# The sample tile of the K, V and Q projection: high and low parts side by side in one stationary, two passes for three

**Profile.** How to read it: one execution, slowest core, us unless ns; L and a number is a source line. 1 busy time by engine, 2 the same in 40 slices (tenths; PEclk the granted TensorE clock), 3 DMA queues, 4 the chain that set the end, 5 groups by cost and what they waited for, 6 DMA issues and landing times.

```text
span 1979.7 us, 36613 instructions
## 1 busy us (share of the span) xinstructions
PE 1869.2 (94%) x14058; PEld 1712.9 (87%) x14058; DVE 992.4 (50%) x1668; ACT 638.2 (32%) x1109; POOL 839.2 (42%) x756
## 2 busy tenths in 40 slices
PE   7999988988989999999999998888889999999997
PEld 6999978887879999999997886555559999999997
DVE  4887545555464542541555434555552552452452
ACT  4432333334324321221233322344343331221221
POOL 4455544134455554654672000000026754563556
PEclk9999999999989999999999999999999999999998
DMA  5122310000446323223223232877854322322221
GB/s 141 54 74 75 84 30 22 1 0 0 120 117 173 94 74 87 85 75 96 67 71 109 100 104 69 314 275 261 307 165 114 98 83 74 96 85 74 86 64 52
DMA packets 244819, 201.63 MB, mean 102 GB/s; under 512 B 7573, under 2 KB 217751, under 8 KB 244481
## 3 DMA queue, kind: packets, MB, share of 16 engines
q1 hardware_dynamic: 235556, 170.48, 28.6%
q10 hardware_dynamic: 9164, 29.80, 4.1%
HBM read 187.72 MB, written 12.53 MB: 101 GB/s over the span
## 4 chain that ended last, share of the span: by engine, by line
PE 80%; DVE 7%; ACT 3%; issue 3%; POOL 1%; ACTq 1%; DMA 1%; SPq 0%; DVEq 0%; POOLq 0%
PE PS L687 76%; PE PS L690 4%; DVE f L1349 2%; DVE f L1419 2%; ACT f L1916 2%; ACT f L1919 1%; POOL f L2375 1%; ACTq L2284 1%; DVE f L1346 1%; DMA f<-in_cache_k 1%; ACTq L2282 0%; DVE r L1653 0%; DVE f L1576 0%; DVE f L1795 0%; POOL r L2385 0%
## 5 line engine op out<-in xcount | busy, mean ns | idle before, releaser
L687 PE MATMUL PS<-r,r 128*128 128x288 f32 (+2 forms) x9168 | 1312.0, 304 | 6.5 <-DVE r L1365 2.8
L687 PEld LDWEIGHTS PS<-r,r 128*128 128x128 f32 x9168 | 1261.5, 188 | 39.5 <-DVE r L1365 3.5
L1349 DVE TENSOR_TENSOR f<-PS,f 128x512 f32<-128x512 f32 (+7 forms) x454 | 221.1, 513 | 482.8 <-PE PS L687 472.4
L2538 POOL TENSOR_TENSOR r<-f,r 128x1024 fp32r<-128x1024 f32 x128 | 313.3, 2451 | 297.6 <-ACT r L1919 297.1
L1919 ACT ACTIVATE r<-f 128x1024 fp32r<-128x1024 f32 (+3 forms) x251 | 236.6, 955 | 446.0 <-PE PS L687 351.5
L687 PE MATMUL PS<-f,f 128*32 128x256 f32 (+14 forms) x2124 | 234.8, 377 | 25.6 <-ACT f L1919 10.1
L2375 POOL TENSOR_TENSOR f<-f 128x1 f32<-128x1 f32 (+4 forms) x149 | 103.8, 697 | 309.4 <-PE PS L687 196.2
L690 PE MATMUL PS<-f,f 128*128 128x128 f32 (+7 forms) x1190 | 170.6, 287 | 52.7 <-DVE f L1349 17.5
L1919 ACT ACTIVATE f<-PS 128x512 f32<-128x512 f32 (+3 forms) x212 | 114.3, 558 | 324.7 <-PE PS L690 185.9
L687 PEld LDWEIGHTS PS<-f,f 128*32 128x32 f32 (+4 forms) x2124 | 144.2, 145 | 83.1 <-issue 46.1
L690 PEld LDWEIGHTS PS<-f,f 128*128 128x128 f32 (+7 forms) x1190 | 134.4, 146 | 93.3 <-issue 48.0
(11 more groups left out here) (76 smaller groups left out, 735.6 us busy)
## 6 DMA issues: line engine op xcount, KB each, us to landing
f<-in_f_w_up SPq DMA_DIRECT2D x88, 512.0 KB, 3.9
f<-in_cache_k SPq DMA_DIRECT2D x64, 512.0 KB, 5.6
f<-in_cache_v ACTq DMA_DIRECT2D x56, 512.0 KB, 6.5
f<-in_a_w_in SPq DMA_DIRECT2D x32, 512.0 KB, 4.3
f<-in_f_w_down SPq DMA_DIRECT2D x32, 512.0 KB, 3.8
f<-in_a_w_out SPq DMA_DIRECT2D x16, 512.0 KB, 4.4
f<-in_w_kv SPq DMA_DIRECT2D x8, 1024.0 KB, 5.3
out<-f SPq DMA_DIRECT2D x13, 512.0 KB, 4.6
```

Of the source, the lines that this page charges most:

```text
L687: return nc.tensor.matmul(out, lhsT, rhs, start=start, stop=stop)
L1349: return V.tensor_tensor(out, a, b, op)
L2538: G_.tensor_tensor(upW.lo2[n], upW.raw2[n], upW.hi_f[n], ALU.subtract).then_inc(w_lo, 1)
```

**Starting point.**

- time, median of 3 runs: 1982.74 us (1982.22 to 1989.27)
- span of the profiled execution: 1979.7 us
- instructions: 36613
- PE busy (matmul): 1869.2 us (94%)
- PE weight loads: 1712.9 us (87%), beside the matmuls
- DVE / ACT / GpSimd busy: 992.4 / 638.2 / 839.2 us (50 / 32 / 42%)
- chain that ended last: PE 80%, DVE 7%, ACT 3%, issue 3%

**Reference program.**

```python
def shared_kv(h, pos, kv_norm, w_kv):
    kv = rmsnorm(h, kv_norm) @ w_kv                       # 1024 x 2048
    k = rope(kv[..., :B_QD].reshape(B, L, 2 * B_HEADS, B_DH), pos)
    v = kv[..., B_QD:].reshape(B, L, B_HEADS, B_VD)
    return k, v

def diff_layer(h, k_all, v_all, q_pos, k_pos, w_q, lam_vecs, subln, w_out, lam_init):
    q = rope((h @ w_q).reshape(B, L, 2 * B_HEADS, B_DH), q_pos)   # 1024 x 1024
    ...
    o = diff_attention(q, k_all, v_all, q_pos, k_pos, lam)
```

**Modification.** For the sample tile the stationary holds the high parts of the 64 rows in columns 0 to 63 and their low parts in columns 64 to 127. One pass over the high weights and one over the low weights put high-row products in the upper half of the PSUM bank and low-row products in the lower half, so the sum of the halves has all four products, low by low included. ACT copies the lower half to SBUF (`sample_low`), DVE adds it to the upper half into `tssum` (`sample_sum`), and rotation and V store read `tssum`. The second copy of the high parts, on ACT, is gone, and DVE's copy of the low parts goes to the other tile.

```diff
@@ -303,6 +303,7 @@
         assert o <= O_R
         ident_b, causal_b, new_b = at_b(O_ACC, P), at_b(O_ACC + 64, P), at_b(O_ACC + 128, NS * ST)
         hsq, hrb, sqs = at(O_SQ, SEQ), at(O_RB, SEQ), at(O_NT, H, ST)
+        tslow, tssum = at(O_SQ, 512), at(O_RB, 512)
         ATm = [at(O_S + n * 512, 512) for n in range(2)]
         ytok = [at(O_R + n * D, D) for n in range(NT + 1)]
         gfin = at(O_S, D)
@@ -359,6 +360,7 @@
         s_out = sem("s_out")
         kv_mm, rope_read, rope_done, v_done, kt_tr, kt_ev = (sem(n) for n in (
             "kv_mm", "rope_read", "rope_done", "v_done", "kt_tr", "kt_ev"))
+        ts_low, ts_sum = sem("ts_low"), sem("ts_sum")
         lam_v, lam_e, lam_ok = sem("lam_v"), sem("lam_e"), sem("lam_ok")
         psc, pmx, pex, pam, pat, pae, ppv, poe = (sem(n) for n in (
             "psc", "pmx", "pex", "pam", "pat", "pae", "ppv", "poe"))
@@ -1113,7 +1115,11 @@
                         pe.wait_ge(xl_ready, X_KV + k + 1)
                     hi, lo = kv_hi[h][:, j, :], kv_lo[h][:, j, :]
                     c = slice(t * P, (t + 1) * P)
-                    last = mm3(PS[:, t, :], xh[:, k, c], xl[:, k, c], hi, lo, k == 0, k == KB - 1)
+                    if t < NT:
+                        last = mm3(PS[:, t, :], xh[:, k, c], xl[:, k, c], hi, lo, k == 0, k == KB - 1)
+                    else:
+                        mm(PS[:, t, :], xh[:, k, SEQ:TD], hi, k == 0, False)
+                        last = mm(PS[:, t, :], xh[:, k, SEQ:TD], lo, False, k == KB - 1)
                 return last
 
             for n in range(6):
@@ -1124,7 +1130,7 @@
                         if h == 0 and n == 0 and t in (0, 2, 4):
                             pe.wait_ge(cm_evac, B_DN[0] + 7 + t // 2)
                         if n == 0 and h == 0 and t == NT:
-                            pe.wait_ge(dup, 2)
+                            pe.wait_ge(dup, 1)
                         if h == 0 and n in (1, 2):
                             pe.wait_ge(rope_read, 5 * (n - 1) + t + 1)
                         elif h == 0 and n in (3, 4):
@@ -1368,7 +1374,7 @@
             def double(base):
 
                 dve.wait_ge(xl_ready, base + 8)
-                copy(xl[:, :, T:TD], xl_f[:, :, SEQ:T]).then_inc(dup, 1)
+                copy(xh[:, :, T:TD], xl_f[:, :, SEQ:T]).then_inc(dup, 1)
 
 
             for m in range(KB):
@@ -1750,16 +1756,27 @@
             link(tt(cosr, C[:, C_COS:C_COS + 320].rearrange("p (t d) -> p t d", d=64), bc(rt, 64), ALU.mult))
             link(tt(sinr, C[:, C_SIN:C_SIN + 320].rearrange("p (t d) -> p t d", d=64), bc(rt, 64), ALU.mult))
 
+            def sample_sum(n):
+
+                dve.wait_ge(ts_low, n + 1)
+                if n in (3, 4):
+                    dve.wait_ge(v_done, 5 * (n - 2))
+                tt(tssum[0:ST], PS[0:ST, NT, :], tslow[0:ST], ALU.add).then_inc(ts_sum, 1)
+
             def rope(r, m, t, c):
 
                 rows = P if t < NT else ST
-                ps = PS[0:rows, t, :].rearrange("p (h d) -> p h d", d=64)
+                ps = (PS[:, t, :] if t < NT else tssum[0:ST]).rearrange("p (h d) -> p h d", d=64)
                 cs = bu(cosr[0:rows, t, :], 8)
                 s1 = bu(sinr[0:rows, t, 0:32], 8)
                 s2 = bu(sinr[0:rows, t, 32:64], 8)
                 a3 = ra[0:rows, :].rearrange("p (h d) -> p h d", d=64)
                 b3 = rbb[0:rows, :].rearrange("p (h d) -> p h d", d=64)
-                dve.wait_ge(kv_mm, m + 1)
+                if t < NT:
+                    dve.wait_ge(kv_mm, m + 1)
+                else:
+                    sample_sum(m // 5)
+                    dve.wait_ge(ts_sum, m // 5 + 1)
                 if r:
                     dve.wait_ge(rope_done, r)
                 link(tt(a3, ps, cs, ALU.mult))
@@ -1786,6 +1803,7 @@
                         c = (b0 if b0 < 15 else b0 - 15) * P
                         dve.wait_ge(tr_done, 2 + q)
                         copy(rowsK[b0 // 15][0:TF, c:c + (b1 - b0) * P], PS[0:TF, 7, 0:(b1 - b0) * P]).then_inc(tr_evac, 1)
+                    sample_sum(n)
                     low_kv(2 * n + 3)
 
 
@@ -1941,10 +1959,6 @@
                     copy(xh[:, k, 0:T], hT[:, k, :]).then_inc(xh_ready, 1)
                 else:
                     A.activation(xh[:, k, 0:T], hT[:, k, :], ACT.Copy, scale=gT[:, k, n:n + 1]).then_inc(xh_ready, 1)
-
-            def double(base):
-                act.wait_ge(xh_ready, base + 8)
-                copy(xh[:, :, T:TD], xh_f[:, :, SEQ:T]).then_inc(dup, 1)
 
             def weights(w, n):
 
@@ -2209,7 +2223,6 @@
                         high(m, None)
                         if m in (4, 6):
                             half(m // 2 - 2)
-                    double(X_KV)
 
             def half(n):
                 act.wait_ge(ld_kv[n % 2], 16 * (n // 2 + 1))
@@ -2234,6 +2247,12 @@
                     copy(KTn[:, 4 * c:4 * c + 4, :], src[:, :, 0:ST]).then_inc(kt_ev, 1)
                 else:
                     f(QT[:, 4 * c:4 * c + 4, SEQ:T], src[:, :, 0:ST], ACT.Copy, scale=0.125).then_inc(kt_ev, 1)
+
+            def sample_low(n):
+
+                if n:
+                    act.wait_ge(ts_sum, n)
+                copy(tslow[0:ST], PS[ST:P, NT, :]).then_inc(ts_low, 1)
 
             norm(2, 0, False, 7)
             for n in range(6):
@@ -2248,10 +2267,17 @@
                         rows = P if t < NT else ST
                         act.wait_ge(kv_mm, 5 * n + t + 1)
                         c = slice((n - 2) * 512, (n - 1) * 512)
-                        dst = Vp[:, t, c] if t < NT else Vn[0:ST, c]
-                        A.activation(dst, PS[0:rows, t, :], ACT.Copy, scale=rt[0:rows, t:t + 1]).then_inc(v_done, 1)
+                        if t == NT:
+                            sample_low(n)
+                            act.wait_ge(ts_sum, n + 1)
+                        src, dst = (PS[:, t, :], Vp[:, t, c]) if t < NT else (tssum[0:ST], Vn[0:ST, c])
+                        A.activation(dst, src, ACT.Copy, scale=rt[0:rows, t:t + 1]).then_inc(v_done, 1)
                 else:
-                    for t in range(NT if n == 5 else NT - 1):
+                    last = NT - 1 if n == 5 else NT - 2
+                    for t in range(last + 1):
+                        if t == last:
+                            act.wait_ge(kv_mm, 5 * n + 5)
+                            sample_low(n)
                         turned(5 * (n if n < 2 else n - 2) + t)
                 if 2 * n + 3 < 12:
                     act.wait_ge(kv_mm, 5 * n + 5)
```

**Estimate beforehand.** PE was taken to set the pace in the projection stage: -11.1 us for removed passes plus 1.4 us for copy, addition and hand-overs gave -9.7 us, so 1982.7 became 1973.0 us, 8 times in 10 within 1969.5 to 1976.5 us.

**Effect.** Run time went down by 0.55%.

| | before | after |
|---|---|---|
| time, median of 6 runs each | 1982.48 us (1980.04 to 1989.27) | 1972.78 us (1967.51 to 1975.0) |
| ratio, 95% interval | | 0.9945 (0.9929 to 0.996) |
| span of the profiled execution | 1979.7 us | 1970.9 us |
| instructions | 36613 | 36535 |

A forecast was written before the change was run, and what follows sets the result against it.

The forecast's parts named there:

- The passes: Projection stage, sample tile: one of three passes removed, 48 passes at 0.231 us, saving 11.1 us, all on PE's path.
- Copy and addition in the first five groups: Projection stage, first five column groups: ACT's copy and DVE's addition lie beside PE, no stall expected.
- Copy and addition in the last group: End of sixth group: copy, addition and two hand-overs lie on the path, adding 1.4 us.
- A lead for the value loads: Behind the last product: value loads wait for it alone, gain 1.4 us lead, which may hide some of that cost.
- The strongest way to slower: Projection stage: PE waits in five groups for copy, addition, weights' low part, 20 us, ending near 1993 us; slower 0.03.

**Why the prediction was right.**

The forecast was 1973.0 us, and 1972.78 us was measured. The main cause is that 48 passes left a stage, the projection, in which PE waits only once, 1.9 us: from its first pass to its last product the stage fell from 180.72 to 170.00 us. With the 48 passes gone and neither copy nor addition the kernel took 1971.19 us against 1982.33 us.

**The passes: right in kind, 0.4 us too large.** Forecast: 48 passes at 0.231 us, 11.1 us. Measured: 10.72 us, 0.223 us a pass; against the kernel with three passes and the new steps 10.90 us, 0.227. The forecast took the mean of long pieces of the chain. A 12-pass piece less an 8-pass piece gives (2.78 - 1.87) / 4 = 0.228 us. Other pieces, before and then after, give from 0.208 us (22.19 - 20.53 over 8 passes) to 0.245 us (14.06 - 13.08 over 4):

```profile
1110.15 14.06 PE PS L687 x60
...
1131.05 22.19 PE PS L687 x96
```

```profile
1110.81 13.08 PE PS L689 x56
...
1130.76 20.53 PE PS L689 x88
```

Why the pieces differ is not shown, so a price from one or two of them is uncertain by that much.

The Trainium skill (TensorE: Matmul & The Clock Gate, "Back-to-back issue gap") gives about 216 ns for a warm isolated 512-column matmul and some 131 ns for a sustained stream of weight loads and matmuls. This trace lies at 223 to 231 ns, near the first figure and far from the second.

**Copy and addition in the first five groups: right.** They were forecast to hide beside PE. With and without them the stage takes 170.00 us to its last product, and put into the kernel with three passes they make it 180.90 us against 180.72.

**Copy and addition in the last group: right.** Forecast 1.4 us, from 0.60 + 0.68 and two hand-overs. Measured 1.35 us with three passes (4.20 against 2.85 us from the last product to the end of the last turn), 1.42 us with two (4.43 against 3.01). The second figure is the first plus 0.23 us for a last turn at half clock, less 0.16 us (3.01 against 2.85): without the steps the last rotation of the kernel with two passes has to wait for the rotation ahead of it, a wait that the copy covers. With them left out in the last group alone the stretch is 3.02 us, so that group pays all. ACT's copy took 0.60, DVE's addition 0.69 us.

**A lead for the value loads: wrong.** The forecast said that the value loads wait for the last product alone and might hide some of the 1.4 us. Nothing was credited for it, so the sum didn't suffer. In the trace the first value loads come behind eight loads of keys, on the same queue, which waits for the last turn ahead of them all. The queue's timeline before (start us, us, queue, line, what), and then after:

```profile
1225.64 11.61 SPq L629 DMA_DIRECT2D f<-in_cache_k  x8
1238.02 8.03 SPq L629 DMA_DIRECT2D f<-in_cache_v  x8
```

```profile
1220.81 13.54 SPq L631 DMA_DIRECT2D f<-in_cache_k  x8
1235.12 8.03 SPq L631 DMA_DIRECT2D f<-in_cache_v  x8
```

**The strongest way to slower didn't come.** It wanted PE to wait in five groups for the weights' low part behind copy, addition and rotation. PE's only wait in the stage, 1.9 us for the first rotation, is the same before and after.

**How much of the match is luck.** The mechanism is shown, and the sizes of both terms to within 0.4 us; that the forecast and the median meet within 0.22 us is luck. By the trace the stage gives 9.14 us: 10.72 us up to the last product, less a tail that is 1.58 us longer (4.43 against 2.85), of which 0.23 us is a last turn that ran at half clock (0.70 against 0.47 us). The medians differ by 9.7 us, and code that the change doesn't touch scatters by more than these differ: in five profiles the stage's first pass lies between 1040.25 and 1045.33 us. What stays open is whether the page loop behind the stage gains a little too. From the last turn to the first convolution in the second layer's feed-forward part the two profiles with three passes took 328.6 and 328.3 us, the three with two passes 327.0, 325.9 and 325.4 us, with a granted clock of 0.99 against 1.00 over 260 us of it; that is too few profiles to settle it, and no run was made for it. The medians don't settle it either. Against the kernel before, the changed kernel was 9.70 us faster, the one with two passes and no steps 11.14 us faster and the one with three passes and the steps 1.85 us slower, where their stages give 9.14, 10.56 and 1.53 us; the intervals of the ratios are 6 to 8 us wide.

**What to carry to other kernels.**

When a stationary is filled with copies because its tile is narrow, the spare columns can hold the low parts, and a split product needs two passes, one copy and one addition in place of three passes. Price it in two parts, as here: the passes count where the chain is PE alone, and the steps that join the halves counted only in the last group, where no product is left to cover them. Take the price of a pass from many pieces of the chain and keep their spread: here the mean of two pieces said 0.231 us, pairs of pieces 0.208 to 0.245, and the 48 passes together brought 0.223 each.

**What the runs showed of the hardware.**

Half the rows don't halve an operation: the copy of 64x512 out of PSUM took 594 ns on ACT, against 600 ns for 128x512, and DVE's 64x512 operation 679 to 682 ns against 690.

PE's granted clock has the two levels 2.4 and 1.2 GHz here, 1.00 and 0.50 in the windows, and falls after PE has stood idle, not at the same point in each run. Behind the last product of the changed kernel PE was busy 0.65 us of 3.73 us, and its last turn and what followed up to 1230 us ran at 0.50 (columns here: stretch, length, PE busy, granted clock, DMA share, GB/s):

```profile
1215.33:1219.06 3.73, 0.65 (x4) 0.96 0.01 2
1219.06:1219.76 0.70, 0.69 (x4) 0.50 0.00 0
```

In the kernel with three passes and the steps the gap was as long, 3.73 us, and the same turn ran at full clock:

```profile
1221.46:1225.19 3.73, 0.42 (x4) 1.00 0.01 2
1225.19:1225.66 0.47, 0.46 (x4) 1.00 0.00 0
```

The Trainium skill (TensorE: Matmul & The Clock Gate, "Part 1: The HAM clock gate") says that the array runs at one of two rates by how busy it has lately been, and that the moment at which the rate rises varies from run to run. The trace agrees on the two rates, 1.00 and 0.50, and these rows show that the fall varies too, behind gaps of the same length.

Such falls go with the scatter ahead of the stage. Before and then after, from 550 us to the first layer's first feed-forward convolution, in code that the change doesn't touch:

```profile
550.00:634.20 84.20, 76.30 (x468) 0.92 0.57 159
```

```profile
550.00:638.60 88.60, 80.42 (x480) 0.88 0.55 151
```

In five profiles this stretch took 83.5, 83.8 and 84.2 us at a clock of 0.92, and 87.5 and 88.6 us at 0.88; from there to the stage's first pass all five took 406.7 to 406.9 us. Between 620 and 630 us the clock was 1.00 in the profile before and 0.74 in the one after. So the 4.30 us by which the stage began later arose in this stretch; that the clock is all of it isn't shown.
